# Splitting the running sums on ScalarE one step ahead, and four moves around it, in a two-block transformer kernel

**Trace summary.** One profiled execution on the slowest core, in us unless ns is written; L12 is line 12 of the kernel. 1 busy time (PEld: TensorE's weight loads), 2 busy tenths in 40 slices (PEclk: granted clock), 3 DMA queues, 4 the chain that ended last, 5 costly groups with the idle time before them and its releaser, 6 DMA issues. The chain is left out here.

```text
span 2711.5 us, 36716 instructions
## 1 busy us (share of the span) xinstructions
PE 2616.8 (97%) x13899; PEld 2088.2 (77%) x13899; DVE 1233.5 (45%) x1717; ACT 668.6 (25%) x1317; POOL 1186.3 (44%) x946
## 2 busy tenths in 40 slices
PE   7999889999999999999999978998999999999998
PEld 6787458888888888887888767844888888888877
DVE  3233543323333333344634056565235555555568
ACT  3200761200000000024232245464131111111123
POOL 4342144244444444443555342418425555555553
PEclk9999999999999999999999989999999999999999
DMA  3111103111111111122111000002111111111112
GB/s 130 47 48 43 48 17 109 32 47 51 50 46 46 50 50 48 51 82 78 40 51 47 20 2 2 17 1 80 60 32 47 50 46 50 46 50 46 50 54 78
DMA packets 91024, 131.73 MB, mean 49 GB/s; under 512 B 9269, under 2 KB 57632, under 8 KB 90920
## 3 DMA queue, kind: packets, MB, share of 16 engines
q1 hardware_dynamic: 88288, 121.76, 14.7%
q10 hardware_dynamic: 2632, 8.51, 0.8%
HBM read 121.82 MB, written 8.42 MB: 48 GB/s over the span
## 5 line engine op out<-in xcount | busy, mean ns | idle before, releaser
L115 POOL TENSOR_TENSOR w_hi<-w_raw,zero 128x512 fp32r<-128x512 f32 x320 | 380.0, 1188 | 995.1 <-PE bank L1095 450.5
L1093 PE MATMUL bank<-xt_hi,w_hi 128*128 128x512 f32 x1232 | 479.5, 389 | 0.8 <-DVE x_sb L1326 0.8
L1095 PE MATMUL bank<-xt_hi,w_lo 128*128 128x512 f32 x1232 | 479.4, 389 | 0.0
L1094 PE MATMUL bank<-xt_lo,w_hi 128*128 128x512 f32 x1232 | 479.4, 389 | 0.0
L117 POOL TENSOR_TENSOR w_lo<-w_raw,w_hi 128x512 fp32r<-128x512 f32 x320 | 464.6, 1452 | 25.1
L1430 DVE TENSOR_TENSOR x_sb<-bank,x_sb 128x512 f32<-128x512 f32 x320 | 221.2, 691 | 203.5 <-PE bank L1129 203.2
L1093 PEld LDWEIGHTS bank<-xt_hi,w_hi 128*128 128x128 f32 x1232 | 231.2, 188 | 49.2 <-DVE x_sb L1326 1.2
L1095 PEld LDWEIGHTS bank<-xt_hi,w_lo 128*128 128x128 f32 x1232 | 231.2, 188 | 48.1
L1094 PEld LDWEIGHTS bank<-xt_lo,w_hi 128*128 128x128 f32 x1232 | 231.2, 188 | 48.0
L1388 DVE COPY hidden_raw<-bank 128x512 f32<-128x512 f32 x44 | 30.4, 692 | 326.0 <-PE bank L1095 326.0
L178 PE MATMUL bank<-xt_hi,w_hi 128*128 128x512 f32 x448 | 174.6, 390 | 0.0
(11 more groups left out here) (541 smaller groups left out, 4807.8 us busy)
## 6 DMA issues: line engine op xcount, KB each, us to landing
w_raw<-in_w_gate_up_dram SPq DMA_DIRECT2D x88, 256.0 KB, 3.1
w_raw<-in_w_ffn_up_dram SPq DMA_DIRECT2D x88, 256.0 KB, 3.0
w_raw<-in_w_mix_in_dram SPq DMA_DIRECT2D x56, 256.0 KB, 2.7
w_raw<-in_w_down_dram SPq DMA_DIRECT2D x44, 256.0 KB, 2.6
w_raw<-in_w_ffn_down_dram SPq DMA_DIRECT2D x44, 256.0 KB, 2.6
w_raw<-in_w_in_dram SPq DMA_DIRECT2D x40, 256.0 KB, 2.7
x_sb<-in_x_dram SPq DMA_DIRECT2D x4, 1024.0 KB, 8.3
gate_rows<-gate_sums SPq DMA_DIRECT2D x8, 512.0 KB, 5.5
```

The costliest lines, as they stand in the source:

```text
L115: pool.tensor_tensor(m.w_hi[:, u, :], m.w_raw[:, u, :], zeros, ALU.add).then_inc(m.hi_done, 1)
L1093: pe.matmul(m.psum[b][:, :], u_hi[:, col], m.xt_hi[:, k, tok], start=k == 0, stop=False)
L1094: pe.matmul(m.psum[b][:, :], u_hi[:, col], m.xt_lo[:, k, tok], start=False, stop=False)
L1095: mm = pe.matmul(m.psum[b][:, :], u_lo[:, col], m.xt_hi[:, k, tok], start=False, stop=k == KD - 1)
```

**Timings so far.**

| what | value |
|---|---|
| time, median of 3 runs | 2711.11 us (2709.6 to 2711.96) |
| profiled execution: own time, span | 2713.51 us, 2711.5 us |
| busy TensorE, VectorE, ScalarE, GpSimd | 97%, 45%, 25%, 44% |
| first TensorE instruction (L307), idle until the vector rows' DMA | 11.63 us |
| first product of the first projection (L323) | 20.48 us |
| steps 16 to 23 of attention, first sum of each (L2498) | 1828.51 to 1867.38 us |
| `read_stage` left, next stage's first product (L1065) | 1883.20 us |
| granted TensorE clock, 1870 to 1880 and 1880 to 1890 us | 0.91, 0.58 of full speed |

**Computes.**

```python
xn = rms_norm(x, mix_norm_g[l]);  h = xn @ w_in[l]          # start of block 1
...
# block 2, for each 128-query block:
z = jnp.einsum('bqhd,bkhd->bhqk', q[:, start:end], k[:, :end]) * scale
log_beta = jax.nn.log_sigmoid(z)
log_one_minus = jnp.where(strict, jax.nn.log_sigmoid(-z), 0.0)
tail = lax.cumsum(log_one_minus, axis=3, reverse=True) - log_one_minus
A = jnp.where(strict, jnp.exp(log_beta + tail), 0.0)
outs.append(jnp.einsum('bhqk,bkhd->bqhd', A, v[:, :end]))
...
o = rmsnorm(o, w_gdn_norm[l]) * jax.nn.silu(heads(gz))      # output of the delta rule
x = x + jnp.concatenate([y_sc, y_gdn, y_sb], axis=-1) @ w_mix_out[l]
```

**Change tried.** From step 16 on ScalarE writes `acc_hi` (a copy with rounding) and GpSimd only `acc_lo`. VectorE makes the addition to `acc` of step p+1 behind the cap of step p+2, and no longer at the head of the next step. GpSimd splits the first four weight slices at the head of `read_stage` (with `elast` moved to another address, since it lay where `w_lo` is written), and the convolution branch's remainders ahead of the attention's. The third pair of gated outputs is turned in the last step, in the banks of the first pair. In `first_stage` ScalarE loads its table ahead of its DMA issues, and it squares and scales the fourth tile of x.

```diff
@@ first_stage, ScalarE
+            act.preload_act_table_set(LN_EXP)
             act.wait_ge(made, 1)
...
-            act.preload_act_table_set(LN_EXP)
...
-                act.wait_ge(sq_d, j + 1)
+                if j == 1:
+                    step(act.activation(junk_a[:, :], x_sb[:, 3, :], ACT.Square, accum_out=ss[:, 3:4]))
+                else:
+                    act.wait_ge(sq_d, DVE_SQUARES.index(j) + 1)
...
             square_pair(1)
+            act.wait_ge(rdone, 2)
+            act.activation(scaled[:, 3, :], x_sb[:, 3, :], ACT.Identity, scale=rs[:, 3:4]).then_inc(scl, 1)
@@ first_stage, VectorE
-                for t in (2 * j, 2 * j + 1):
+                for t in (2 * j, 2 * j + 1) if j != 1 else (2,):
...
             scale(0)
-            square(1)
+            scale(1)
             dve.wait_ge(made, 5)
...
-            scale(1)
@@ read_stage, GpSimd
+            split_first(m, pool, m.slices)
             for c in range(NT):
...
-            for p in range(SPLIT_FROM, L):
-                for u, h, bank, g, b in units(p):
-                    pool.wait_ge(later, u - LAG + 1)
-                    if p >= SPLIT_FROM + 2:
-                        pool.wait_ge(summed, u - LAG + 1)
-                    pool.tensor_tensor(acc_hi[:, h, :], acc[:, h, :], m.zero[:, 0:1].to_broadcast([P, HALF]),
-                                       ALU.add).then_inc(later_split, 1)
-                    pool.wait_ge(later_split, 2 * (u - 2 * SPLIT_FROM) + 1)
-                    pool.tensor_tensor(acc_lo[:, h, :], acc[:, h, :], acc_hi[:, h, :].bitcast(F32),
-                                       ALU.subtract).then_inc(later_split, 1)
             pool.wait_ge(gated, NT)
-            pool.wait_ge(weighed, QUIET)
             for k in range(2):
                 pool.wait_ge(sc_hi, k + 1)
                 pool.tensor_tensor(m.xt_lo[:, k, :], sc[:, k, :], m.xt_hi[:, k, :].bitcast(F32), ALU.subtract)
-            split_first(m, pool, m.slices)
+            for p in range(SPLIT_FROM, L):
+                for u, h, bank, g, b in units(p):
+                    if p >= SPLIT_FROM + 2:
+                        pool.wait_ge(summed, u - LAG + 1)
+                    pool.wait_ge(later_hi, u - 2 * SPLIT_FROM + 1)
+                    pool.tensor_tensor(acc_lo[:, h, :], acc[:, h, :], acc_hi[:, h, :].bitcast(F32),
+                                       ALU.subtract).then_inc(later_split, 1)
@@ read_stage, TensorE
-                    for i in range(2):
+                    for i in range(2 if p == L - 2 else 4):
                         turn_gates(2 * (p + 2 - L) + i)
...
-            for i in range(4, 8):
+            for i in (6, 7):
                 turn_gates(i)
@@ read_stage, VectorE
                 if p + 2 < L:
-                    add_later(p)
+                    if p < SPLIT_FROM:
+                        add_later(p)
                     cap(p + 2)
+                    if SPLIT_FROM <= p + 1 < L - 2:
+                        add_later(p + 1)
@@ read_stage, ScalarE
+            def later_high(p):
+                for u, h, bank, g, b in units(p):
+                    act.wait_ge(later, u - LAG + 1)
+                    if p >= SPLIT_FROM + 2:
+                        act.wait_ge(summed, u - LAG + 1)
+                    act.activation(acc_hi[:, h, :], acc[:, h, :], ACT.Copy).then_inc(later_hi, 1)
...
                 weights(p)
+                if SPLIT_FROM <= p + 2 < L:
+                    later_high(p + 2)
                 if p + 2 < L:
                     logs(p + 2)
@@ program
-            "elast": m.at("elast", [P, HG, NT], 118.75)}
+            "elast": m.at("elast", [P, HG, NT], 206.75)}
```

More of the change, by code:

```diff
@@ L219, in first_stage @@
     cols = [1544, 1544 + 512, 1024, 0, 512]
+    DVE_SQUARES = (0, 2, 3)
     VECTORS = ("mix_norm_g", "out_norm_g", "ffn_norm_g", "w_norm_mix_2", "w_norm_ffn_2", "b_s", "w_sconv_2",
@@ L432, in square @@
                 if j:
-                    dve.wait_ge(sq_d, j)
+                    dve.wait_ge(sq_d, DVE_SQUARES.index(j))
                 x = x_sb[:, 2 * j + 1, :]
@@ L2391, in read_stage @@
     capped, soft, later = (m.sem(f"sb_{n}") for n in ("capped", "soft", "later"))
-    later_split = m.sem("sb_later_split")
+    later_hi, later_split = m.sem("sb_later_hi"), m.sem("sb_later_split")
     exped, logged, weighed, y_hi, y_lo = (m.sem(f"sb_{n}") for n in ("exp", "ln", "weights", "out_hi", "out_lo"))
@@ L2398, in read_stage @@
     LAG = 4
-    QUIET = 28
     def units(p):
@@ L2409, in turn_bank @@
     def turn_bank(i):
-        return 2 * ((L + i // 2) % 3) + i % 2
+        return 2 * ((L + (0, 1, 0, 2)[i // 2]) % 3) + i % 2
     with nc.Block() as block:
@@ L2506, in sums @@
                         else:
-                            pe.wait_ge(later_split, 2 * (u - 2 * SPLIT_FROM) + 2)
+                            pe.wait_ge(later_split, u - 2 * SPLIT_FROM + 1)
                             pe.matmul(m.psum[bank][:, :], all_r[:, :], acc_hi[:, h, :], start=False, stop=False,
@@ L2525, in turn_gates @@
                 h, k = i // 4, i % 4
-                if i < 6:
-                    pe.wait_ge(weighed, 2 * (L - 3 + i // 2) + i % 2 + 1)
+                if i in (4, 5):
+                    pe.wait_ge(g_lo, i - 3)
                 else:
-                    pe.wait_ge(g_lo, i - 5)
+                    pe.wait_ge(weighed, 2 * (L - 3 + min(i // 2, 2)) + i % 2 + 1)
                 pe.wait_ge(gated, NT)
@@ L2591, in add_later @@
                     else:
-                        dve.wait_ge(later_split, 2 * (u - 2 * SPLIT_FROM) + 2)
+                        dve.wait_ge(later_split, u - 2 * SPLIT_FROM + 1)
                     dve.wait_ge(soft, u + 1)
@@ L2632, in _ @@
                         gate_low(2 * (p + 2 - L) + i)
+            for i in (4, 5):
+                gate_low(i)
             output_low(L - 1)
-            for i in range(4, 8):
+            for i in (6, 7):
                 gate_low(i)
@@ L2697, in _ @@
                     output_high(p - 1)
+            for i in (4, 5):
+                gate_high(i)
             output_high(L - 1)
-            for i in range(4, 8):
+            for i in (6, 7):
                 gate_high(i)
```

**After the run.** The kernel needs nearly the same time, 0.27% less.

| | before | after |
|---|---|---|
| time, median of 10 runs each | 2711.86 us (2709.6 to 2714.72) | 2704.57 us (2702.96 to 2708.26) |
| profiled execution: own time, span | 2713.51 us, 2711.5 us | 2704.12 us, 2702.0 us |
| busy TensorE, VectorE, ScalarE, GpSimd | 97%, 45%, 25%, 44% | 97%, 46%, 25%, 43% |

The ratio of the times is 0.9973, with a 95% interval of 0.9965 to 0.9980: the changed kernel is faster by 7.3 us, and by 5.4 to 9.5 us within the interval. The forecast was 13.1 us less (2698.0, range 2694.0 to 2702.5), so the time lies outside the range, on the side of the smaller gain. The two traced executions lie 9.5 us apart; single runs of one kernel differ by some 5 us, so one trace each can't settle a microsecond.

What follows compares the result with a forecast made beforehand. The prediction took VectorE to set the read stage's end and TensorE to bound the attention's steps and the projection. Its terms, 4.8 + 0.7 + 3.4 + 3.0 + 1.2 = 13.1 us less, gave 2698.0 us, range 2694.0 to 2702.5.

Steps and rivals of the forecast that it cites:

- GpSimd's idle time: Before step 16 GpSimd waited 56.5 us; weight splitting and the convolution's remainders were to move to where it has nothing to do.
- the third pair: End of the read stage: turning the third pair a step earlier takes perhaps 0.7 us more from VectorE's tail.
- the start's 3.0 us: First stage: x's fourth tile leaves VectorE, the projection starts about 3 us earlier, and this stays because TensorE bounds it.
- The steps: Attention's steps: with the addition in VectorE's wait, TensorE bounds the step; of 0.84 us in five steps, 3.4 us taken.
- The end of the stage: End of the read stage: with GpSimd's last weight splitting moved away, VectorE sets the end, 4.8 us less.
- The clock behind the gap: First products after the read stage: a gap of some 3.5 us may spare the lower clock; 1.2 us counted.

**Why the forecast had the right direction and twice the size.**

The change puts three things together: an earlier start, a re-cut of the attention's steps (ScalarE rounds the running sums, VectorE adds one step ahead), and GpSimd's other work moved to the head of the stage, with a third pair of gated outputs turned in the last step. The kernel became 7.3 us faster; 13.1 were forecast. Three terms of the forecast failed: GpSimd's idle time was taken as free and cost 1.6 us, the third pair was to win 0.7 us and lost 0.9, and of the start's 3.0 us at most 1.6 reached the end.

**The main cause of the gain is the re-cut of the steps.** Put alone into the kernel before it gave 9.6 us (2703.2 us, ratio 0.9961), no less than the whole change (0.9973). It works twice. From the first sum of step 16 (TensorE's first product of a step on `softplus`) to that of step 23, the last, it took 34.11 instead of 38.87 us, because the addition now stands in VectorE's wait for Exp and Ln, and TensorE bounds the step at 4.9 us. And GpSimd, rid of the rounding, reached its own tail 2.9 us ahead of step 23's first sum instead of 1.4 us behind it, so the next stage followed 0.77 us after VectorE's end instead of 5.10.

**The steps.** The forecast had TensorE as their new bound and took 3.4 us for five of them. The mechanism was right and the term too small: 4.7 us in the traces. The step came down to 4.88 us on the mean, all the way to TensorE's own 4.9, and the first one, 5.2 us before, gained as well. What had made the steps long shows in the kernel before:

```profile
1834.17 1.29 DVE L2602 TENSOR_TENSOR later<-later,softplus 128x512 f32<-128x512 f32 x2
...
1838.79 1.27 POOL L2445 TENSOR_TENSOR later_lo<-later,later_hi 128x512 fp32r<-128x512 f32 x1
1839.08 2.13 DVE L2602 TENSOR_TENSOR later<-later,softplus 128x512 f32<-128x512 f32 x2
```

In the step from 1833.71 VectorE's two additions took 1.29 us and the step 4.91; in the next the additions met a remainder of GpSimd, took 2.13 us, and the step took 5.75. Both differences are 0.84 us. So the forecast saw the addition on VectorE's chain, but not that GpSimd held it up. This is read from rows; no run removes the hold-up alone. In the changed kernel the additions still take 2.4 us, but the step no longer waits for them.

**The end of the stage.** The forecast took 4.8 us for splitting the slices early, since VectorE would then set the end. The changed trace has just that: 5.10 us of wait became 0.32. The sum is right here, but the early splitting wasn't needed for most of it. With the early splitting alone the kernel took 3.5 us less; with the steps alone GpSimd's tail had already left the path but for some 0.45 us (0.77 against 0.32). With both, and neither the early remainders nor the third pair, the stage took 137.59 us, and with the steps alone 137.99.

**"GpSimd has nothing to do" there: this step failed.** The forecast read GpSimd's idle time ahead of step 16 as room at no cost. The convolution's remainders landed beside VectorE's copies in the attention's first steps; two copies took 2.89 us instead of 0.36, and TensorE waited 1.59 us. With the remainders back behind the attention's, and the third pair, which acts in the last step only, put back too, the copies took 0.35 us again and step 16 came 1.6 us earlier after the stage's entry, its first product. The copies ended 0.09 us behind GpSimd's remainders (1771.70 and 1771.61). The Trainium skill, page "SBUF — State Buffer", section "Who interferes with whom", says that a copy of VectorE within SBUF can need a pair of ports that it shares with GpSimd, that the pair is locked rather than split, and that whoever issues second waits for the other's whole instruction. The trace agrees with that.

**The third pair: this step failed too.** The forecast took 0.7 us off VectorE's tail. It became 0.90 us longer, 11.62 us from step 23's first sum against 10.72, and with that edit undone it was 10.74, as it was with the remainders early and the third pair late. In the last step TensorE now turns two pairs, 1.91 us, ahead of the last values. Those values, in the kernel before and after the change:

```profile
1871.09 1.94 PE L2520 MATMUL bank<-weights,sv_t 128*64 128x512 f32 x8
```

```profile
1867.29 1.94 PE L2520 MATMUL bank<-weights,sv_t 128*64 128x512 f32 x8
```

They start 4.60 us behind the first sum of step 23 (1862.69) instead of 3.71 (1867.38), and they release the rest.

**The start: its lead didn't last.** The forecast said that the projection would start 3 us earlier and that this stays, TensorE being the bound from there. The first half held, 3.35 us. The second didn't: the start alone gave 1.6 us in the medians (0.9996, interval 0.9987 to 1.0005), undoing it in another kernel cost 1.6 us, and the change gained 7.3 us with it and 6.8 without (ratios 0.9973 and 0.9972). None of these three is clear of the spread of single runs. In the traces 0.6 to 0.9 us go within 50 us: VectorE scales the seventh and eighth tile of x earlier, and so beside GpSimd's weight splitting, which was over by then before. The timeline of the changed kernel, and then the same rows of the kernel before:

```profile
30.83 2.49 DVE L446 TENSOR_SCALAR x_scaled<-x_sb,x_rstd 128x1024 f32<-128x1024 f32 x2 [0.65 <-ACT x_rstd L384]
31.15 1.62 POOL L287 TENSOR_TENSOR first_lo<-w_raw,first_hi 128x512 fp32r<-128x512 f32 x1
...
33.37 1.09 PE L302 MATMUL bank<-ident,x_scaled 128*128 128x128 f32 x8 [0.73 <-DVE x_scaled L446]
```

```profile
34.05 1.42 DVE L440 TENSOR_SCALAR x_scaled<-x_sb,x_rstd 128x1024 f32<-128x1024 f32 x2 [0.65 <-ACT x_rstd L380]
36.08 1.03 PE L301 MATMUL bank<-ident,x_scaled 128*128 128x128 f32 x8
```

The scaling took 2.49 us instead of 1.42, and TensorE waited for it. Another 1.4 us went in the changed trace near 270 us, where VectorE waited 2.2 us for a DMA instead of 0.7; the other two traces with the new start lost only 0.2 us there. Those two lost 3.0 us each between 1600 and 1735 us, where the granted clock stayed at 0.50 from 1605 to 1615 us (0.85 and 0.81 before). At the entry of the read stage the three traces with the new start stood at 1733.15 to 1734.34, the five without it at 1734.40 to 1737.33; the means are 1.7 us apart.

**The clock behind the gap.** The forecast counted 1.2 us, in case a gap of 3.5 us spares the drop. The gap was 4.38 us, the drop came but was shorter, and 1.0 us was won (the lead grew from 8.6 to 9.5 us over the first 13 us of the next stage). That is luck. With the read stage changed alone the gap was again 4.38 us, but the products ran at the lower level for 5.7 us, longer than the 4.8 us before the change, and 0.4 us was lost. Gaps of 3.50 and 3.51 us in three other kernels were followed by a drop in two and by none in the third. So the runs show no dependable gain here.

**The terms put together.** Without the clock the sizes are 4.8 for the end, 4.7 for the steps, 0.9 off for the third pair and 1.6 off for the held-up copies, which makes 7.0 us, and 0.5 to 1.6 us for the start: 7.5 to 8.6 us, against 7.3 measured (5.4 to 9.5). The same sizes fit the other kernels: the early splitting and remainders alone 4.8 - 1.6 = 3.2 us (3.5 measured), the steps alone 4.8 + 4.3 = 9.1 (9.6), the change without the new start 7.0 (6.8), and without the new start, the early remainders and the third pair 9.5 (9.1).

**What stays open.** The traced stage is shorter by 8.5 us and the medians by 7.3, and the same excess of 1 to 2 us shows in the kernels with the read stage alone, the early splitting alone and the steps alone. The trace of the kernel before exaggerates: its granted clock from 1765 to 1780 us was 0.77, where the changed kernel and the one with the steps alone had 0.89, which is some 1.7 us of full speed. This hid the 1.6 us of the held-up copies in the sum from entry to step 16 (94.11 and 94.18; 92.37 with the steps alone, whose code is the same up to step 14). Two of the eight traces had 0.77; how often the kernel before does that wasn't measured. Nor is it settled what the start is worth, and whether an earlier start lengthens the drops between 1600 and 1735 us or met them by chance.

**What to carry to other kernels.**

Before adding up the gains of several edits, ask which engine's queue each of them empties: here relieving GpSimd of one operation a step also emptied its tail, and the second edit made for that tail had nothing left to win. Idle time of GpSimd was free room here only where VectorE wasn't copying, adding or scaling within SBUF on the critical path at the same moment; look up what VectorE does in that stretch before moving work there. A lead at the start of a kernel of several stages is worth what reaches the end of the last one, and has to be measured there.

**What the runs showed of the hardware.**

- VectorE's copy of 128x128 within SBUF took 0.22 us alone and up to 2.38 us beside a GpSimd subtraction of 128x1024; a scaling of two 128x1024 tiles took 2.49 us instead of 1.42 beside one of 128x512.
- Two additions of 128x512 within SBUF took VectorE 1.29 us alone and 2.13 to 2.41 us beside GpSimd's subtractions of 128x512.
- After a wait of 3.5 us TensorE's granted clock fell to its lower level, 1.2 GHz, in two executions, with products of 0.63 us for 2.7 and 5.3 us, and stayed at 2.4 GHz in a third, with products of 0.40 us. After a wait of 4.38 us the lower level lasted 2.7 us in one execution and 5.7 us in another.
- ScalarE's rounding copy of 128x512 took 0.62 to 0.63 us, against 1.03 to 1.42 us for GpSimd's.
